# A two-layer encoder: modulation loads taken by pairs of features, and the router fed from unnormalised tokens

**Profile.** One profiled execution on the slowest core, in us unless ns is written; L12 is line 12 of the kernel. 1 busy time (PEld: TensorE's weight loads), 2 busy tenths in 40 slices (PEclk: granted clock), 3 DMA queues, 4 the chain that ended last, 5 costly groups with the idle time before them and its releaser, 6 DMA issues.

```text
span 1070.7 us, 13295 instructions
## 1 busy us (share of the span) xinstructions
PE 1033.4 (97%) x5148; PEld 861.0 (80%) x5148; DVE 902.1 (84%) x888; ACT 656.7 (61%) x548; POOL 126.6 (12%) x92
## 2 busy tenths in 40 slices
PE   2999999999999999999999999999999999999997
PEld 1998886787888888888868898998788888888885
DVE  6988769878989989898876688677789998999986
ACT  4833355435777777777755443345567776777774
POOL 0174012000000000001002344412000000000100
PEclk9999999999999999999999999999999999999999
DMA  9967888671999989999946764747449999899992
GB/s 370 419 267 310 318 336 348 268 293 40 361 385 376 388 314 398 374 365 398 404 190 286 321 256 184 290 168 303 171 172 376 357 401 372 325 393 364 391 380 84
DMA packets 48290, 335.01 MB, mean 313 GB/s; under 512 B 5467, under 2 KB 5723, under 8 KB 8802
## 3 DMA queue, kind: packets, MB, share of 16 engines
q1 hardware_dynamic: 46786, 329.38, 78.4%
q0 software_dynamic: 576, 1.60, 0.8%
q10 hardware_dynamic: 864, 3.15, 0.7%
HBM read 330.41 MB, written 4.19 MB: 313 GB/s over the span
## 4 chain that ended last, share of the span: by engine, by line
PE 86%; DVE 7%; DMA 3%; ACT 2%; issue 2%; POOL 0%; SPq 0%; DVEq 0%; POOLq 0%
PE ps L694 32%; PE ps L414 19%; PE ps L719 16%; PE ps L499 9%; DMA ring<-stream_dram 3%; DVE ring L1253 2%; PE ps L608 2%; DVE w_low L302 2%; PE ps L473 1%; PE ps L704 1%; PE ps L861 1%; PE ps L480 1%; ACT w_high L294 1%; PE ps L552 1%; PE ps L664 0%
## 5 line engine op out<-in xcount | busy, mean ns | idle before, releaser
L302 DVE TENSOR_TENSOR w_low<-ring,w_high 128x2048 fp32r<-128x2048 f32 x260 | 605.3, 2337 | 95.5 <-ACT w_high L294 93.1
L294 ACT CAST w_high<-ring 128x2048 fp32r<-128x2048 f32 x260 | 496.1, 1913 | 205.7 <-DMA ring<-stream_dram 49.7
L694 PE MATMUL ps<-w_high,h_high 128*128 128x512 f32 x504 | 158.3, 395 | 0.0
L694 PE MATMUL ps<-w_high,h_low 128*128 128x512 f32 x504 | 156.0, 391 | 0.0
L694 PE MATMUL ps<-w_low,h_high 128*128 128x512 f32 x504 | 135.1, 390 | 0.0
L694 PEld LDWEIGHTS ps<-w_low,h_high 128*128 128x128 f32 x504 | 94.6, 188 | 20.4
L694 PEld LDWEIGHTS ps<-w_high,h_low 128*128 128x128 f32 x504 | 94.6, 188 | 20.1
L694 PEld LDWEIGHTS ps<-w_high,h_high 128*128 128x128 f32 x504 | 92.0, 188 | 17.4
L719 PE MATMUL ps<-w_high,piece_high 128*128 128x512 f32 x256 | 80.2, 392 | 0.0
L719 PE MATMUL ps<-w_high,piece_low 128*128 128x512 f32 x256 | 79.6, 390 | 0.0
L1171 POOL TENSOR_TENSOR ada_acc<-ada_acc,ring 128x1024 f32<-128x1024 f32 x16 | 52.2, 3260 | 228.5 <-DVE ada_acc L1242 160.2
(11 more groups left out here) (221 smaller groups left out, 1340.1 us busy)
## 6 DMA issues: line engine op xcount, KB each, us to landing
ring<-stream_dram SPq DMA_DIRECT2D x308, 1024.0 KB, 7.3
y_kept_dram<-scratch ACTq DMA_DIRECT2D x6, 512.0 KB, 8.1
rows<-gate_bias_dram SPq DMA_DIRECT2D x4, 512.0 KB, 9.4
x<-x_dram SPq DMA_DIRECT2D x1, 1024.0 KB, 9.8
out_dram<-xn SPq DMA_DIRECT2D x4, 256.0 KB, 2.4
area<-decay_dist_dram SPq DMA_DIRECT2D x1, 512.0 KB, 13.0
rows<-final_g_dram SPq DMA_DIRECT2D x1, 512.0 KB, 4.1
const<-const_dram SPq DMA_DIRECT2D x1, 384.0 KB, 12.2
```

Of the source, the lines that this page charges most:

```text
L294: act.copy(w_high[:, m % SPLIT], ring[:, n % RING]).then_inc(high_ready, 1)
L302: dve.tensor_tensor(w_low[:, m % SPLIT], ring[:, n % RING], w_high[:, m % SPLIT].bitcast(F32), ALU.subtract).then_inc(low_ready, 1)
L694: last = pe.matmul(ps[:, 2 * (e % 2) + h, :], a[:, k, (g % 2) * P:(g % 2 + 1) * P], w[:, m % SPLIT, kc, h * 512:(h + 1) * 512], start=(k = ...
```

**Old kernel.**

| What | us |
|---|---|
| median of 3 runs | 1073.34 |
| the profiled execution, its own time | 1072.72 |
| its span | 1070.7 |
| PE busy (share of the span) | 1033.4 (97%) |
| DVE busy | 902.1 (84%) |
| ACT busy | 656.7 (61%) |
| first dense matmul starts | 32.34 |
| second column group's first matmul starts | 55.44 |
| chain of small decay operations on VectorE (L1356 to L1364) | 14.11 to 15.85 |
| last mixer matmuls of layer 0 start | 238.10 |
| first expert matmul of layer 0 starts | 259.15 |
| TensorE's granted clock | 0.996 |

**Task.**

```python
c_act = silu(c)
for i in range(2):
    sh1, sc1, g1, sh2, sc2, g2 = split(c_act @ w_ada[i] + b_ada[i], 6)
    h = rmsnorm(x, norm_g[i, 0]) * (1 + sc1) + sh1
    x = x + g1 * mixer(h)
    h = rmsnorm(x, norm_g[i, 1]) * (1 + sc2) + sh2
    x = x + g2 * moe(h)          # scores = sigmoid(h @ router_w); one group of 4 experts per token, 2 of its experts
return rmsnorm(x, final_g)
```

**Change tried.** Head: the stream brings, for each of four pairs of features, a granule of job 0, one of job 1 and a dense granule. VectorE sums both jobs, stores that pair's shift and scale, and forms the low part of that dense granule; ScalarE makes the two blocks of `h_high`, the granule's high part and then the full `h`. x is loaded ahead of the ring, and VectorE instead of ScalarE normalises it. Router: the turned x, not the normalised one, meets router weights that were multiplied with the scale earlier; the root of each token and a summed bias (shift times router weights) are applied to the 16 logits, and the sigmoid comes after the transposition. The low parts of the second token tile and of the second expert granule are formed later in VectorE's order.

```diff
-    plan += ada((0, 1))
+    for kp in range(4):
+        plan += [("ada", 0, kp), ("ada", 1, kp), ("dense", m)]
+        m += 1
 ScalarE
+            for pair in range(4):
+                act.wait_ge(pair_stored, pair + 1)
+                act.wait_ge(xn_turned, pair + 1)
+                for k in (2 * pair, 2 * pair + 1):
+                    act.activation(h_high[:, k, :], ps[...], ACT.Identity, scale=mod[...], bias=mod[...]).then_inc(h_high_s, 1)
+                if pair:
+                    step(pair)
+                for k in (2 * pair, 2 * pair + 1):
+                    act.activation(h_ret[:, k, :], ps[...], ACT.Identity, scale=mod[...], bias=mod[...]).then_inc(h_full, 1)
...
             for i in range(6):
                 for j in range(4):
                     m = 4 * i + j
-                    if m:
+                    if m >= 2:
                         step(m + LEAD)
                     if i == 0:
                         if j == 0:
                             act.wait_ge(lg_ready, 3)
...
                         act.activation(prob[:, j, :], dist[:, 0, :], ACT.Exp, ...)
                         act.activation(scratch[:, j % 2, :], dist[:, 1, :], ACT.Exp, ...)
 VectorE
+            add_ada(0, 0)
+            scale_x(0)
+            add_ada(1, 0)
+            store_pair(0)
+            step(0)
+            for kp in (1, 2, 3):
+                add_ada(0, kp)
+                h_low_pair(kp - 1)
+                add_ada(1, kp)
+                store_pair(kp)
...
+                step(kp)
+            h_low_pair(3)
             dve.wait_ge(act_chain, 2)
...              (the small decay operations, the last of which raises lg_ready to 3)
 VectorE, experts(layer)
-                low_tokens(0)
-                h_of(stage, h_moe, False)
-                low_tokens(1)
-                split_low(dve, m0 + LEAD - 1)
+                root_back(stage, 0)
+                scale_tile(0)
+                for pair in (2, 3):
+                    dve.tensor_copy(h_moe[...], ps[...]).then_inc(h_full, 1)
+                low_tokens(layer, 0)
+                root_back(stage, 1)
+                scale_tile(1)
+                dve.wait_ge(logits_done, layer + 1)
+                dve.tensor_copy(scratch[...], ps[...]).then_inc(raw_taken, 1)
                 find_slots(layer)
...
                 gathered_low(0, (1,))
+                split_low(dve, m0 + LEAD - 1)
                 find_gates()
```

More of the change, by code:

```diff
@@ L94, in dense @@
         assert not parts
-    plan += ada((0, 1))
-    dense(24 + 8, ada(range(2, 8)), (4, 6, 8, 10, 12, 13, 14, 15, 16, 17, 18, 19, 20, 21, 22, 23) + 4 * (26,) + (27, 28, 29, 30))
+    for kp in range(4):
+        plan += [("ada", 0, kp), ("ada", 1, kp), ("dense", m)]
+        m += 1
+    dense(20 + 8, ada(range(2, 8)), (0, 2, 4, 6, 8, 9, 10, 11, 12, 13, 14, 15, 16, 17, 18, 19) + 4 * (22,) + (23, 24, 25, 26))
     dense(4 * MOE_GRAN)
@@ L483, in dense_cols_first, with turn_x, spread_router_bias @@
                 return ins
+            def turn_x(layer):
+                for t in range(TT):
+                    pe.wait_ge(x_ready, 2 * TT * layer + t + 1)
+                    for k in range(KC):
+                        last = pe.transpose(ps[:, 4 * layer + k // 2, (k % 2) * SEQ + t * P:(k % 2) * SEQ + (t + 1) * P],
+                                            x[:, t, k * P:(k + 1) * P], ident)
+                        if t == TT - 1 and k % 2:
+                            last.then_inc(xn_turned, 1)
+            def spread_router_bias(layer):
+                pe.wait_ge(router_ready, layer + 1)
+                pe.matmul(ps[:, 6, 0:KC * N_EXPERTS], ones[:, :], router_scaled[:, 1, :, :].rearrange("p k e -> p (k e)"),
+                          start=True, stop=True).then_inc(bias_spread, 1)
             started = {}
@@ L518, in _ @@
             last.then_inc(c_row_spread, 1)
+            pe.wait_ge(small_s, 16)
+            keep_going(2, 7, small)
             pe.wait_ge(const_s, 16)
             turn_xn(0)
-            pe.wait_ge(ada_dve, 7)
-            keep_going(0, 5, c_row)
             for i in range(6):
@@ L557, in _ @@
                         last = dense_cols_first(m)
+                        if m < 3:
+                            last.then_inc(w_used, 1)
+                            keep_going(4, 3, small)
+                            continue
                     elif i < 2:
@@ L622, in experts @@
                 stage = 2 * layer + 1
-                keep_going(7, 9)
-                turn_xn(stage)
+                logits_bank, place_bank, idle_bank = (4, 5, 7) if layer == 0 else (0, 1, 3)
                 if layer:
                     pe.wait_ge(gate_stored, 4)
-                for k in range(KC):
-                    pe.wait_ge(h_act if k < 4 else h_dve, (4 * layer if k < 4 else 12 * layer + KC) + k % 4 + 1)
-                    last = pe.matmul(ps[0:N_EXPERTS, 4, 0:SEQ], router_w[:, k, :], h_moe[:, k, :], start=(k == 0), stop=(k == KC - 1))
+                keep_going(7, 3)
@@ new lines, in experts @@
+                turn_x(layer)
+                keep_going(idle_bank, 1)
+                for pair in (0, 2, 1, 3):
+                    pe.wait_ge(h_act if pair < 2 else h_full, (2 * layer if pair < 2 else (KC + 2) * layer + KC) + pair % 2 + 1)
+                    for k in (2 * pair, 2 * pair + 1):
+                        last = pe.matmul(ps[0:N_EXPERTS, logits_bank, 0:SEQ], router_scaled[:, 0, k, :], h_moe[:, k, :],
+                                         start=(k == 0), stop=(k == KC - 1))
@@ L630, in experts @@
                 last.then_inc(logits_done, 1)
-                keep_going(7, 1)
-                pe.wait_ge(scores_by_expert, layer + 1)
+                pe.wait_ge(raw_taken, layer + 1)
                 for t in range(TT):
-                    last = pe.transpose(ps[:, 5, (t + 1) * N_EXPERTS:(t + 2) * N_EXPERTS], scratch[0:N_EXPERTS, 0, t * P:(t + 1) * P],
-                                        ident[0:N_EXPERTS, 0:N_EXPERTS])
+                    last = pe.transpose(ps[:, place_bank, (t + 1) * N_EXPERTS:(t + 2) * N_EXPERTS],
+                                        scratch[0:N_EXPERTS, 0, t * P:(t + 1) * P], ident[0:N_EXPERTS, 0:N_EXPERTS])
@@ L644, in experts @@
+                pe.matmul(ps[:, place_bank, GROUPS:2 * GROUPS], upper, members[:, GROUPS:], start=True, stop=False)
+                pe.matmul(ps[:, place_bank, GROUPS:2 * GROUPS], ones[:, :], members[:, 0:GROUPS], start=False, stop=True)\
                     .then_inc(place_done, 1)
-                keep_going(7, 2)
+                keep_going(idle_bank, 3)
                 pe.wait_ge(xn_low_s, TT * (layer + 1))
@@ L899, in square_and_root, with h_of @@
                 for t in range(TT):
[L900 to L911, removed]
+                    root_of(stage, t)
+            def h_of(stage, steps):
+                layer = stage // 2
+                act.wait_ge(columns_stored, 2 * stage)
+                for k in range(KC):
                     act.wait_ge(xn_turned, 4 * stage + k // 2 + 1)
-                    act.activation(to[:, k, :], ps[:, bank + k // 2, (k % 2) * SEQ:(k % 2 + 1) * SEQ], ACT.Identity,
-                                   scale=mod[:, layer, which + 1, k:k + 1], bias=mod[:, layer, which, k:k + 1])\
-                       .then_inc(done, 1)
+                    act.activation(h_high[:, k, :], ps[:, 4 + k // 2, (k % 2) * SEQ:(k % 2 + 1) * SEQ], ACT.Identity,
+                                   scale=mod[:, layer, 1, k:k + 1], bias=mod[:, layer, 0, k:k + 1])\
+                       .then_inc(h_high_s, 1)
                     if k in steps:
@@ L1006, in experts, with high_tokens @@
                 stage = 2 * layer + 1
-                square_and_root(stage)
-                for t in range(TT):
+                def high_tokens(t):
                     act.wait_ge(xn_ready, TT * stage + t + 1)
                     act.copy(xn_high[:, t, :], xn[:, t, :]).then_inc(xn_high_s, 1)
-                h_of(stage, h_moe, False)
-                act.wait_ge(logits_done, layer + 1)
-                act.activation(scratch[0:N_EXPERTS, 0, 0:SEQ], ps[0:N_EXPERTS, 4, 0:SEQ], ACT.Sigmoid).then_inc(scores_by_expert, 1)
+                act.activation(warm[:, stage:stage + 1], eps[:, :], ACT.Sqrt)
+                root_of(stage, 0)
+                for pair in range(2):
+                    act.wait_ge(xn_turned, 4 * stage + pair + 1)
+                    act.copy(h_moe[:, 2 * pair:2 * pair + 2, :],
+                             ps[:, 4 * layer + pair, :].rearrange("p (k n) -> p k n", k=2)).then_inc(h_act, 1)
+                high_tokens(0)
+                root_of(stage, 1)
+                act.activation(warm[:, 4:5], eps[:, :], ACT.Sigmoid)
+                act.wait_ge(logits_ready, layer + 1)
+                act.activation(rt[:, 15, :], rt[:, 14, :], ACT.Sigmoid).then_inc(sigmoid_done, 1)
+                high_tokens(1)
                 def modulate(ks, bank, n=2):
@@ L1247, in add_ada @@
```

(106 more changed lines are left out.)

99 lines of the change are left out of this document (60 added, 39 removed).

**Outcome.** The edit cost 0.97% of the run time.

The changed kernel takes 1084.3 us, the median of 4 runs from 1082.4 to 1085.0, against 1073.23 us before in the same comparison: a ratio of 1.0097, 95% interval 1.0082 to 1.0111. It is slower by 11.1 us. The profiled execution took 1082.4 us and has a span of 1080.6 us, 9.9 more than before.

A forecast was written before the change was run, and what follows sets the result against it. TensorE, busy for 97% of the span, was taken as the bound, so what counts is when its work restarts. 1073.3 + 6 (head) + 0.5 (layer 0) - 1.5 (layer 1) = 1078.3 us, range 1072.5 to 1084.0.

The forecast's parts named there:

- each pair is a loop through two engines: Head, each later pair: VectorE's sums and stores, ScalarE's casts, VectorE's low part in turn, some 11.3 us against TensorE's 5.8.
- the high part of granule 4: Start of second column group: this cast, behind decay chain (until about 57) and four exponentials, comes near 62 us.
- the head costs about 6 us: Head: the second column group starts about 6 us later than before, entered as +6 in the sum.
- The lower clock: Head: a TensorE clock that falls in the gaps could add to the 6 us; no size given.
- The router: Experts: sigmoid's path about 1 us shorter per layer, moved 2.29 us low part delays gates; +0.5 layer 0, -1.5 layer 1.
- the gather: Layer 1, experts: TensorE's clock had been down here before the change; part of the -1.5 us for that layer.
- The other side: Head and routers: loops overlap better, head comes out even, both routers gain about 1.5 us: 1070 us; faster 0.14.

**Why the prediction was right in its direction and too small in its size.**

The main cause: the new order of the head, by pairs, makes VectorE and ScalarE wait for each other, and puts the decay chain (VectorE's small operations on the decay), the exponentials that need it and GpSimd's products of them behind the last pair. That costs TensorE twice: at the start of the second column group, and some 40 us later at the gate sum, the product of GpSimd's finished `ada_acc` with ones. Of the 11.06 us by which the mixer of layer 0 ends later, 4.25 lie before the second column group and 6.81 behind its start. With the old head put back and the new router kept, the kernel took 1073.3 us against 1073.87 before the change, a ratio of 0.9999: the head carries the loss.

The forecast was slower, 1078.3 us with a range to 1084.0. The kernel is slower, at 1084.3.

- That each pair is a loop through two engines, of some 11.3 us, was right: the trace has 10.8 (low parts start at 27.58, 38.40 and 49.21 us). It holds because ScalarE's cast stands behind its wait for VectorE's stores. With the cast put ahead of that wait the loop took 7.85 us and the kernel 1076.27.
- That the high part of granule 4, the first of the second group, would come behind the decay chain and four exponentials, near 62 us, was right in mechanism and forecast 2.4 us too late: it ended at 59.55. The three loops ended at 51.4 and not near 54, since they began at 18.8 instead of 20 and were shorter, and the decay chain was done at 53.84 and not 57; a load of ScalarE's tables of 1.28 us ahead of the exponentials, which the forecast did not count, took part of that back. With the casts of granules 4 and 5 put ahead of the exponentials the second group started at 55.61 instead of 59.69.
- That the head costs about 6 us is the step that failed. The 6 us were the late start of the second group, and that was taken for the whole loss, as if the other engines fell in behind TensorE. The start was 4.25 us late. The lower clock, named as a possible addition but not priced, made the first matmuls behind it 1.45 us longer (16 steps in 3.37 us where the full clock takes 1.92). These two together, 5.70, come near the 6 by luck: the start was forecast too late, and the clock made up for it. The other 5.4 us were put at nothing. VectorE came to the second pair of rotations of the first group's results at 70.90 us instead of 59.94, GpSimd to the end of its sum 10.3 us late, and TensorE stood 2.94 us at the gate sum and then ran it at the lower clock (granted 0.72 over 102 to 108 us): 3.45 us from its start to that of the next matmuls, 1.72 before. That is 4.67 us of the 5.4; the rest lies in pieces too small to follow. The lateness came to light 40 us behind the place where it arose. When the decay chain and three heads' exponentials were put early, the second group started even later (60.72) and the kernel still took only 1077.66 us, against 1073.37 for the kernel before on the same chip, because this second stall was gone.
- The router, forecast at +0.5 in layer 0 and -1.5 in layer 1, together -1.0: the trace gives -0.37 and -0.60 (the changed kernel's lateness goes from 11.06 at the mixer's end to 10.69 at the third expert granule in layer 0; from 10.68 at an expert transposition of layer 0, 514.82 before and 525.50 after, to 10.08 at layer 1's third granule), together about -1.0. The sum came out by luck, because the errors of its parts cancelled. The first expert product gained 1.94 us in layer 0, more than the 1 us forecast, and the low part moved ahead of the gates took back 1.57. In layer 1 the gather did run at the full clock as forecast (granted 1.00 over 786 to 792 us, against 0.72 over 778 to 784 before), 4.0 us instead of 5.4 from its first matmul to the first expert product, but the same low part took back 1.61.
- The other side, a head that comes out even, did not happen by itself. It did with both reorderings of ScalarE, the casts ahead of the wait for the pair and ahead of the exponentials (1074.01 us, ratio 1.0006). So loading by pairs need not lose; the order of the work around it decides. A head faster than the old one wasn't reached: in that run TensorE began the second group 6.4 us early and lost 8.2 us again, much of it through VectorE's wait of 5.32 us for GpSimd. Whether an order exists that keeps both gains was not tried.

TensorE's clock: after it had stood idle for 4.05 us, the matmuls of the second group started 0.21 us apart, then 0.12 from 62.82 us; the granted clock was 0.77 over 60 to 66 us and 1.00 over 66 to 72. The Trainium skill, page "TensorE: Matmul & The Clock Gate", section "What's actually happening", names two states, 1.2 and 2.4 GHz, the lower after idleness; the trace agrees, with 0.21 against 0.12 us.

**What to carry to other kernels.**

When work is cut into smaller steps so that the matrix engine can start early, write the loop of waits of one step over all engines and put every operation that doesn't need the partner's result (here a cast of 1.9 us) ahead of the wait for it. Then follow the lateness of each other engine to the next place where the matrix engine needs it, and don't stop at its first restart: here 10 us of lateness on VectorE and GpSimd cost 4.67 us at a sum 40 us later, not much less than the 5.70 at the restart. Moving work out of a wait gains only if TensorE does not wait for it at its new place: the low part of 2.29 us cost most of what the shorter router had brought (1.57 of 1.94 us in layer 0).

**What the runs showed of the hardware that had not been expected.**

VectorE and GpSimd slowed each other where their operations overlapped. In the run with the decay chain and the exponentials early, three of GpSimd's products took 5.97 us, 1.99 each; in the changed kernel, with VectorE idle, two took 2.49, 1.25 each. Beside them VectorE's subtraction of 128x512 took 1.75 us instead of 0.69, and its product with running sum of 128x1024 took 2.31 instead of 1.22. The rotations, which read one operand from PSUM, took 2.47 us for four at 61.56 us in that run, beside a sum on GpSimd (59.59 to 63.93 us), no more than the 2.48 to 2.70 of the other rows. The Trainium skill, page "SBUF — State Buffer", section "Who interferes with whom", says that a VectorE instruction with two inputs in SBUF contends with a GpSimd instruction that reads SBUF, while one with at most one does not, as long as it is outside the 2-port performance modes; these rows agree. One row with a single such tensor as input was slowed all the same: VectorE's multiplication of a granule by `c_act` took 1.85 us at 57.58 us in that run, beside a GpSimd product, and 0.75 us in the changed kernel, where it began 0.11 us ahead of a GpSimd product that then took 1.78. No row shows in which mode it ran. The slower VectorE operations account for the 3.2 us by which the third loop grew when the exponentials were moved forward (1.06 for the subtraction, 2.14 for two products).
